# A two-layer hybrid trunk on eight cores: merge by halves, attention from kept products, sums on VectorE, a third feed-forward set, transfers reordered

### Which function is being tuned?

```python
for l in range(DEPTH):
    h = rms_norm(x, mix_norm_g[l])
    a, gl, u_pool, g_conv, g_pool = jnp.split(h @ w_in[l], split_at, axis=-1)
    yc = causal_dwconv(a * jax.nn.sigmoid(gl), conv_dw_w[l]) + conv_dw_b[l]   # 31 taps
    yc = jax.nn.silu(layer_norm(yc, conv_ln_g[l], conv_ln_b[l])) @ w_conv_out[l]
    zp = multiscale_pool(u_pool)
    yp = jnp.einsum("bsgc,gcd->bsgd", zp, w_pool_grp[l]).reshape(b, s, d) * pool_scale[l]
    merged = jax.nn.sigmoid(g_conv) * yc + jax.nn.sigmoid(g_pool) * yp
    x = x + merged @ w_out[l]
    q = (rms_norm(x, xattn_norm_g[l]) @ w_q[l]).reshape(b, s, 4, 256)
    k, v = jnp.split(mem_n @ w_kv[l], 2, axis=-1)          # 256 memory tokens
    pr = jax.nn.softmax(jnp.einsum("bshd,bmhd->bhsm", q, k) / 16, axis=-1)
    x = x + jnp.einsum("bhsm,bmhd->bshd", pr, v).reshape(b, s, d) @ w_o[l]
    up = causal_dwconv(rms_norm(x, ffn_norm_g[l]) @ w_up[l], ffn_dw_w[l])     # 3 taps
    gate, val = jnp.split(up, 2, axis=-1)
    x = x + (jax.nn.gelu(gate) * val) @ w_down[l]
return rms_norm(x, final_norm_g)
```

### What was edited?

- Attention. In a first half two products are computed from the memory: QK, the query weights times the keys (1024 x 256 for each head), and VO, the values times the output weights (256 x 1024 for each head). Scores are then H times QK, and the output is the softmax weights (normalized, P) times VO. Both products are stored to DRAM (`keep`) and in the second half read back through the ring in place of the query and output weights. The sum of the exponentials over the two memory tiles is formed on VectorE ahead of one denominator matmul.
- Merge: all channels of s = 0, then all of s = 1, in place of both s for each channel; the output projection follows without its interleaved first part.
- The sums of squares of the next half's x are added on VectorE, and one matmul replaces eight; the squares are spread differently.
- Feed-forward: three sets of accumulators and inputs in place of two; the gelu of a pair stands behind the next pair's evictions; three chunks stand ahead of the statistics sum in place of two.
- Transfers: the finished output of a half is stored behind the gathers of the next mixer; the next half's x is loaded in pieces as its places come free. In the first stage x comes over two queues, and the first two weight blocks come in quarters, consumed in another order.

Lines that only leave the old attention, and ScalarE's and VectorE's counterparts of plain shape, are cut.

```diff
     if hf == 0:
-        names += ["kv0", "kv1", "kv2", "kv3"]
-    names += ["wq0", "wq1", "woa0", "woa1"]
+        names += ["kv0", "kv1", "wq0", "wq1", "kv2", "kv3", "woa0", "woa1"]
+    else:
+        names += ["qk0", "qk1", "vo0", "vo1"]
     for gi in range(3):
...
-        put("wq%d" % j, kblock(inp["w_q"][l], r(512 * j, 512 * (j + 1))))
+        put("wq%d" % j, kblock(inp["w_q"][l].T[512 * j:512 * (j + 1)], r(1024)))
...
-    F = [sb("F%d" % k, 1040, F32) for k in range(4)]
+    LNB = sb("LNB", 1, F32)
+    F = [sb("F%d" % k, 1040, F32) for k in range(6)]
+    UBX = [sb("UB%d" % k, 1056, BF16) for k in range(2)]
...
+        def unit_sum(u, s):
+            ps = claim(("usum", u, s), ("uln", u, s))
+            w.wait_ge(*at("usadd", u, s, 7))
+            mm(ps[:], ONESK[:], H(7, s), True, True).then_inc(sems[done("g_sum", "usum", u, s)], 1)
...
-            for c in range(8):
-                for s in range(2):
+            for s in range(2):
+                for c in range(8):
...
-                if c < 5:
-                    gate(22 + 2 * c)
-                    gate(23 + 2 * c)
+                    if c < 5:
+                        gate(22 + 2 * c + s)
...
-            pss = [claim(("wo", i, oc, 0), ("xadd", "wo", i, oc, 0)) for oc in range(3)]
-            for kc in range(8):
-                w.wait_ge(*at("mg", i, kc, 0))
-                for oc in range(3):
-                    ins = mm(pss[oc][:], blks[0][:, kc * 512 + oc * 128:kc * 512 + (oc + 1) * 128], half(MG[kc], 0), kc == 0, kc == 7)
-                    if kc == 7:
-                        ins.then_inc(sems[done("g_res", "wo", i, oc, 0)], 1)
-            for k in range(3, 16):
+            for k in range(16):
...
+
+            def memory(kind, c):
+                blk = landed(i, "kv%d" % (c // 4 + 2 * (kind == "v")))
+                ps = claim((kind, i, c), (kind + "c", i, c))
+                for kc in range(8):
+                    w.wait_ge(*at("memn", b, kc))
+                    col = kc * 512 + c % 4 * 128
+                    ins = mm(ps[:, 0:MEM], blk[:, col:col + 128], MEMN(kc), kc == 0, kc == 7)
+                ins.then_inc(sems[done("g_attn", kind, i, c)], 1)
+
+            def query_keys(j, m):
+                blk = landed(i, "wq%d" % j)
+                ps = claim(("qk", i, j, m), ("qkc", i, j, m))
+                for hh in range(2):
                     for dc in range(2):
+                        w.wait_ge(*at("kc", i, 4 * j + 2 * hh + dc))
+                        col = (2 * hh + dc) * 1024 + m * 128
+                        ins = mm(ps[:, hh * MEM:(hh + 1) * MEM], blk[:, col:col + 128], KT[4 * j + 2 * hh + dc], dc == 0, dc == 1)
+                ins.then_inc(sems[done("g_attn", "qk", i, j, m)], 1)
+
+            def value_out(ch, hd, mc):
+                blk = landed(i, "woa%d" % ch)
+                ps = claim(("vo", i, ch, hd, mc), ("voc", i, ch, hd, mc))
+                for dc in range(2):
+                    w.wait_ge(*at("vc", i, 2 * hd + dc))
+                    col = (2 * hd + dc) * 512
+                    ins = mm(ps[:], VT[2 * hd + dc][:, mc * 128:(mc + 1) * 128], blk[:, col:col + 512], dc == 0, dc == 1)
+                ins.then_inc(sems[done("g_attn", "vo", i, ch, hd, mc)], 1)
+
+            def scores(hd, s, mc):
+                blk = landed(i, "qk%d" % (hd // 2)) if hf else QK[hd // 2]
+                ps = claim(("sc", i, hd, s, mc), ("ex", i, hd, s, mc))
+                for kc in range(8):
+                    w.wait_ge(*at("H", n, s, kc))
+                    if hf == 0:
+                        w.wait_ge(*at("qkc", i, hd // 2, kc))
+                    col = kc * 512 + hd % 2 * 256 + mc * 128
+                    ins = mm(ps[:], blk[:, col:col + 128], H(kc, s), kc == 0, kc == 7)
+                ins.then_inc(sems[done("g_attn", "sc", i, hd, s, mc)], 1)
+
+            def denom(hd, s):
                 ps = claim(("den", i, hd, s), ("rln", i, hd, s))
+                w.wait_ge(*at("es", i, hd, s))
+                mm(ps[:], ONES1[:], SQ[hd][:], True, True).then_inc(sems[done("g_attn", "den", i, hd, s)], 1)
 
             def out(oc, s):
...
+                blk = landed(i, "vo%d" % (oc // 4)) if hf else VO[oc // 4]
                 ps = claim(("woa", i, oc, s), ("xadd", "woa", i, oc, s))
                 for kc in range(8):
+                    if hf == 0:
+                        w.wait_ge(*at("voc", i, oc // 4, kc // 2, kc % 2))
+                    w.wait_ge(*at("p", i, kc // 2, s, kc % 2))
                     col = kc * 512 + oc % 4 * 128
+                    ins = mm(ps[:], blk[:, col:col + 128], half(PB[kc], s), kc == 0, kc == 7)
                 ins.then_inc(sems[done("g_res", "woa", i, oc, s)], 1)
...
+            if hf == 0:
+                for c in range(8):
+                    memory("k", c)
+                    if c == 5:
+                        norm_sum(n, 1)
+                used_up(i, "kv0", "k", i, 3)
+                used_up(i, "kv1", "k", i, 7)
+                for j in range(2):
+                    for m in range(8):
+                        query_keys(j, m)
+                    used_up(i, "wq%d" % j, "qk", i, j, 7)
+            for hd in range(4):
+                for mc in range(2):
+                    scores(hd, 0, mc)
+                    if hf == 1 and hd == 1 and mc == 0:
+                        norm_sum(n, 1)
+                if hd > 1:
+                    denom(hd - 2, 0)
+                if hf == 0:
+                    memory("v", 2 * hd)
+                    memory("v", 2 * hd + 1)
+            for hd in range(4):
+                for mc in range(2):
+                    scores(hd, 1, mc)
+                denom(*((hd - 2, 1) if hd > 1 else (hd + 2, 0)))
...
+                for k in range(16):
+                    value_out(k // 8, k % 8 // 2, k % 2)
...
             claim_sums(n + 1)
+            for k in range(16):
                 out(k % 8, k // 8)
+                if k < 2:
+                    denom(2 + k, 1)
                 if k == 9:
                     norm_sum(n + 1, 0)
...
             chunk("fg", 0, 0)
             chunk("fv", 0, 0)
+            chunk("fg", 1, 0)
             norm_sum(n, 1)
-            chunk("fg", 1, 0)
             chunk("fv", 1, 0)
+            chunk("fg", 2, 0)
+            chunk("fv", 2, 0)
...
-            for p in range(2, 15):
+            chunk("fg", 2, 1)
+            chunk("fv", 2, 1)
+            for p in range(3, 15):
...
-                if ahead and 5 <= k <= 8:
-                    unit_sums(u + 1, 0, (2 * k - 10, 2 * k - 9))
-                if ahead and 13 <= k:
-                    unit_sums(u + 1, 1, (2 * k - 26, 2 * k - 25))
+                if ahead and k in (8, 10):
...
 
             if i == 0:
+                for c in range(1, 8, 2):
+                    h.dma_start(out=XT[0][c], in_=xT[0, c * 128:(c + 1) * 128, 0:ST]).then_inc(sems["xt%d_0" % c], 16)
...
                 ln_mean(q)
                 ln_scale(q)
+            if l == 0 and u > 0:
...
             if has_mem(i):
                 mb = mem_batch(i)
                 w.wait_ge(*at("mrs", mb))
...
             u, l, b, hf = place(i)
             n = 3 * i + 1
+
+            def exp_sum(hd, s):
+                e = 2 * (hd + 4 * s) % 8
+                for mc in range(2):
+                    w.wait_ge(*at("ex", i, hd, s, mc))
+                tt(SQ[hd][:], EB[e], EB[e + 1], ALU.add).then_inc(sems[done("v_attn", "es", i, hd, s)], 1)
 
             def weighted(hd, s):
+                for mc in range(2):
                     w.wait_ge(*at("rd", i, hd, s))
+                    tt(half(PB[2 * hd + mc], s), EB[2 * (hd + 4 * s) % 8 + mc], F[hd][:, 0:ST], ALU.mult).then_inc(sems[done("v_attn", "p", i, hd, s, mc)], 1)
+
+            def value_out(ch, hd):
+                w.wait_ge(*at("vo", i, ch, hd, 1))
+                h.tensor_copy(out=VO[ch][:, (2 * hd + 1) * 512:(2 * hd + 2) * 512], in_=psum("vo", i, ch, hd, 1)).then_inc(sems[done("v_attn", "voc", i, ch, hd, 1)], 1)
+
+            if hf == 0:
+                apply(n, 1, range(8))
+                exp_sum(0, 0)
+                exp_sum(1, 0)
+            else:
+                exp_sum(0, 0)
+                apply(n, 1, (0, 1))
+                exp_sum(1, 0)
+                apply(n, 1, range(2, 8))
+            for t in range(2, 8):
+                exp_sum(t % 4, t // 4)
+                weighted((t - 2) % 4, (t - 2) // 4)
+            if hf == 0:
+                for k in range(8):
+                    value_out(k // 4, k % 4)
+            for k in range(16):
                 residual("woa", i, n + 1, k)
+                if k < 2:
+                    weighted(2 + k, 1)
                 if 9 <= k <= 12:
                     apply(n + 1, 0, (2 * k - 18, 2 * k - 17))
...
+                        for ns, c in NEXT_SQUARES[k - 1]:
+                            unit_add(u + 1, ns, (c,))
                     if 9 <= k <= 12 and i < last:
                         unit_apply(u + 1, 0, (2 * k - 18, 2 * k - 17))
```

(171 more changed lines are left out.)

281 lines of the change are left out of this document (125 added, 156 removed).

### What does the profiler show before the change?

How to read it: one execution, slowest core, us unless ns; L and a number is a source line. 1 busy time by engine, 2 the same in 40 slices (tenths; PEclk the granted TensorE clock), 3 DMA queues, 4 the chain that set the end, 5 groups by cost and what they waited for, 6 DMA issues and landing times.

```text
span 3964.2 us, 55386 instructions; the slowest of 8 cores (3924.4 to 3964.2 us)
## 1 busy us (share of the span) xinstructions
PE 3814.7 (96%) x18176; PEld 1783.0 (45%) x18176; DVE 2523.8 (64%) x3336; ACT 1917.3 (48%) x3803; POOL 190.1 (5%) x379
## 2 busy tenths in 40 slices
PE   6999999999899999999989999999999999999998
PEld 2444454444444445444444444544444444454443
DVE  3648665487555875559665486564966559655677
ACT  3546444464444644455444564444644455453544
POOL 1000010000000000000010000100000000000000
PEclk9999999999999999999999999999999999999999
DMA  7644363534852346334474524534347424353342
GB/s 136 128 86 70 67 106 65 88 68 72 176 116 52 62 77 118 58 58 75 104 141 107 94 56 80 99 71 86 70 105 145 102 56 74 65 114 57 59 78 72
DMA packets 108804, 348.11 MB, mean 88 GB/s; under 512 B 11888, under 2 KB 46960, under 8 KB 83952
## 3 DMA queue, kind: packets, MB, share of 16 engines
q0 software_dynamic: 41760, 275.11, 39.3%
q1 hardware_dynamic: 66768, 69.46, 6.2%
HBM read 586.05 MB, written 16.78 MB: 152 GB/s over the span
## 4 chain that ended last, share of the span: by engine, by line
PE 83%; DVE 6%; DMA 3%; issue 3%; ACT 3%; SPq 1%; DVEq 0%; ACTq 0%; POOLq 0%; POOL 0%
PE ps L418 83%; DMA AR<-AR 2%; DVE X L1101 2%; DVE H L1104 1%; DMA AR<-xT 1%; DVE SQ L1101 1%; ACT RS L795 1%; DVE F L1104 1%; DVE F L1101 1%; ACT AR L795 1%; ACT L795 1%; SPq L1482 0%; DVE X L1104 0%; ACT SQ L795 0%; DMA RING<-wst 0%
## 5 line engine op out<-in xcount | busy, mean ns | idle before, releaser
L418 PE MATMUL ps<-H,RING 128*128 128x512 bf16 x10240 | 2250.4, 380 | 19.0 <-DMA RING<-wst 15.2
L418 PEld LDWEIGHTS ps<-H,RING 128*128 128x128 bf16 x10240 | 1003.4, 98 | 1225.2 <-issue 34.8
L418 PE MATMUL ps<-AR,RING 128*128 128x512 bf16 x4864 | 1077.0, 382 | 29.1 <-DVE F L1101 29.0
L795 ACT ACTIVATE AR<-ps 128x512 bf16<-128x512 f32 (+1 forms) x1040 | 585.7, 598 | 559.7 <-PE ps L418 550.4
L1104 DVE SCALAR_TENSOR_TENSOR F<-AR,VEC,F 128x1024 f32<-128x1024 bf16 (+1 forms) x552 | 665.9, 1234 | 146.8 <-ACT F L795 146.8
L418 PEld LDWEIGHTS ps<-AR,RING 128*128 128x128 bf16 x4864 | 477.3, 98 | 614.1 <-issue 51.7
L1101 DVE TENSOR_TENSOR X<-ps,X 128x512 f32<-128x512 f32 x512 | 342.5, 686 | 303.0 <-PE ps L418 302.6
L795 ACT ACTIVATE SQ<-X 128x512 bf16<-128x512 f32 x384 | 240.6, 629 | 562.1 <-DVE X L1101 558.8
L795 ACT ACTIVATE GB<-F 128x1024 bf16<-128x1024 f32 (+1 forms) x216 | 205.3, 965 | 380.1 <-DVE F L1104 380.0
L1382 POOL DMA_DIRECT2D RING<-wst x280 | 149.9, 535 | 3448.2 <-PE ps L418 3409.0
L1104 DVE SCALAR_TENSOR_TENSOR H<-X,VEC,RS 128x512 bf16<-128x512 f32 x320 | 221.2, 746 | 112.1 <-ACT RS L795 112.1
(11 more groups left out here) (79 smaller groups left out, 1906.9 us busy)
## 6 DMA issues: line engine op xcount, KB each, us to landing
RING<-wst POOLq DMA_DIRECT2D x184, 1024.0 KB, 9.8
RING<-wst POOLq DMA_DIRECT2D x64, 704.0 KB, 6.8
RING<-wst POOLq DMA_DIRECT2D x32, 768.0 KB, 6.8
AR<-AR SPq DMA_DIRECT2D x256, 64.0 KB, 4.6
X<-xT SPq DMA_DIRECT2D x64, 256.0 KB, 12.1
yT<-X SPq DMA_DIRECT2D x64, 256.0 KB, 18.6
AR<-xT SPq DMA_DIRECT2D x40, 256.0 KB, 8.1
WX<-wst POOLq DMA_DIRECT2D x8, 1280.0 KB, 16.3
```

Of the source, the lines that this page charges most:

```text
L418: return h.matmul(ps, lhsT=lhsT, rhs=rhs, start=start, stop=stop)
L795: return h.activation(out=out, in_=in_, func=func, **kw)
```

### How long did it take before?

| what | before |
|---|---|
| time, median of 3 runs (lowest to highest) | 3962.04 us (3961.54 to 4283.68) |
| the profiled execution: time, span of the slowest core | 3965.82 us, 3964.2 us |
| spans of the cores | 3924.4 to 3964.2 us |
| granted TensorE clock, by core | 0.989 to 0.993 |
| TensorE matmuls: busy, count | 3814.7 us (96%), 18176 |
| VectorE busy, ScalarE busy | 2523.8 us (64%), 1917.3 us (48%) |
| DMA on the slowest core | 348.11 MB, mean 88 GB/s |
| chain that ended last: TensorE, VectorE, DMA, issue, ScalarE | 83%, 6%, 3%, 3%, 3% |

### Faster or slower?

The kernel now needs 5.0% less time.

The change made the kernel faster: 3763.62 us against 3962.04 us, medians of four and of three runs; the ratio is 0.9497, 95% interval 0.9479 to 0.9516. The profiled execution took 3762.52 us, its slowest core 3760.9 us; the cores lie between 3754.7 and 3760.9 us, where before they spread from 3924.4 to 3964.2, and their granted clocks are 0.997 and 0.998 (before 0.989 to 0.993).

The account below looks back on a forecast made before the run. The prediction took TensorE to bound the kernel, busy 3814.7 us of a 3964.2 us span. Its sum was 3962 - 68 (work) - 85 (waits) + 14 (new waits) = 3823 us, range 3785 to 3872.

Parts of the forecast that it names:

- Fewer matmuls in attention: Attention: 72 fewer matmuls per second half, -63 us over four; wide ones swapped for narrow in first halves, +4 us.
- the sums on VectorE: Sums moved to VectorE: 42 matmuls taken off TensorE, -9 us.
- The merge: Merge by halves: its first half is ready long before the output projection, so of 31.0 us wait, -24 us.
- Statistics sums, squares, start: Statistics sums get more matmuls ahead, -16 us; at the start, quartered weights and two x queues -12, later squares -4.
- Gathers behind stores: Gathers of convolution input stand behind stores in the queue three times; with the stores later, -29 us.
- New waits: Estimated +14 us: 16 evictions of first product tiles, H of attention's second half, kept products' 4 MB writes before feed-forward.
- The other side: TensorE waits only move, to exponentials, H and late x loads, returning 60 us: about 3890; chances 0.11 within 2%, 0.02 slower.

### Why was the prediction wrong, and where it was right?

The prediction had the direction right and stopped short: it forecast 139 us off 3962 and the kernel came out 198 below it, at 3763.62, outside the range of 3785 to 3872. The main cause of the measured outcome is that TensorE, busy 96% of the time before, got less work and almost no waits: on the slowest core 84 us less work at full clock (103.5 us less busy time, less 19.8 us of clock), 100 us less waiting (137.9 to 38.0 us), and 20 us that it no longer spends at half clock behind its waits. The largest single part is attention: put alone into the kernel before, it took 92 us off (68.7 us of work, the rest shorter waits).

**Fewer matmuls in attention: right, priced too low.** The prediction took 59 us for attention (63 off in the second halves, 4 back in the first) and 9 for the sums on VectorE. Attention alone took 68.7 us of busy time off at equal clock. The gap is the narrow matmul: the prediction priced 256 columns at 0.13 us, from the row of the memory projections before (33.8 us for 256). In three of the four first halves, 32 of these 64 matmuls had run in part at half clock, right behind a wait of 2.7 to 2.9 us, and took 4.9 to 5.3 us instead of 3.7; after, 512 of them take 59.8 us and the products' 256 take 28.6, 0.112 to 0.117 each. For the 512 narrow ones that the change adds, 0.02 us each is 10 us. A row's total is a price only where the clock was full.

**The half clock behind waits: missing from the sum.** This is the step that failed most: the sum counted each wait as long as the trace shows it, and put the slow work behind it at nothing. But TensorE's granted clock fell from 1.0 to 0.5 (2.4 to 1.2 GHz) around many of them and stayed there for some microseconds of work: 12 matmuls in 4 us behind one merge where 20 fit. The lost busy time is 24.6 us before and 4.8 after, so the missing term is 19.8 us; with it the forecast would have been 3803 us, inside the stated range but still 40 above the time measured. That the idleness causes it was shown by filling the waits of the kernel before with matmuls that nothing reads: the same waits, more work, and 22 us less time, with 3.2 us of lost clock. The Trainium skill, page "TensorE: Matmul & The Clock Gate", section "Part 1: The HAM clock gate", says that a gate passes the array's clock at half rate, 1.2 instead of 2.4 GHz, unless TensorE has been busy lately; the trace agrees (granted 0.5 and 1.0).

**The merge: right, and worth twice its term.** The prediction gave 24 us. All 31.0 us of wait went, and with it the half clock behind six of the eight merges, 11.5 us. With the merge put back by channel in the changed kernel the time rose by 46 to 50 us: 30.9 us of wait, and half clock behind all eight merges, 18.5 us.

**Statistics sums, squares, start: right, too cautious.** The waits for the statistics were put down for 16 us and lost 23.3; attention alone accounts for 13.5 of it. Start and squares were put down for 16 and lost 22.3 (first weights 15.2 to 7.2, squares 27.5 to 13.2); how much each move at the start gave was not measured alone.

**Gathers behind stores: right, in size and in cause.** The prediction took 29 us from storing later; 27.1 went. Its reason shows in the times from issue to landing of the first four gathers, 64 KB each: 13.7 to 19.7 us before, with 14 stores of 256 KB just ahead in the queue, and 2.1 to 2.2 us in the changed kernel, with none. With six stores put ahead of them in the changed kernel they took 5.2 to 7.7 us, which TensorE's other work covered, and no time was lost (3763.23 and 3764.68 us). With x loaded late, as before, and no store ahead they took at most 2.4 us; with late x and 14 stores ahead they took 6.7 to 17.6 us, and 18.6 us of TensorE's wait returned. So the delay grows with the stores ahead, and six of them cost nothing here; whether 14 would cost as much with x early was not tried. The Trainium skill, page "DMA: Bandwidth & Descriptors", section "Queues, rings and completion order", says that descriptors of one queue are consumed in ring order on each DMA engine; the landing times are in line with that.

**New waits: did not come.** The prediction added 14 us for evictions, H of the second tile and the stored products. All new kinds of wait together are 3.4 us. The products' stores take 16.2 us each to land (median), and no wait of TensorE is put down to them.

**The other side.** The prediction named the return of 60 us of waits at other places as the way to about 3890 us (its own terms give 3883). They did not return, though one part of that fear was well aimed: with the next x loaded late, as before, the sums on VectorE make TensorE wait 28.7 us and the kernel takes 32 us more. As far as these runs show, the sums pay only beside the earlier loads.

The terms add up: 15.7 us more work taken off than forecast (10 of it the narrow price; the other 5 were not traced to a cause), 19.8 us of clock, 10.6 us of new waits that did not come, and 18.3 us more of the old waits gone, 64.4 us in all, against 203.3 us between the two spans less 139. All four errors point the same way, so none hid another.

The third feed-forward set has no visible share: in the middle of the feed-forward TensorE was already busy 20.00 of 20 us at full clock before. It was not run alone.

### What carries over to other kernels?

Where TensorE is the bound, a wait can cost more than its length, because the work behind it can run at half clock: here 31 us of waits of up to 3.8 us each cost 46 to 50. Add that to the sum, and read prices of matmuls only from stretches at full clock. A saved wait is worth looking for even at 96% busy: here 100 of the 203 us between the spans, and 20 more of clock. A part that looks free, like a sum moved to another engine, can depend on another part of the same change, here the earlier loads of x; try the parts with and without each other.

### What did the runs show of the hardware that was not expected?

- Not every wait of about 3.6 us is followed by the half clock: at the ends of the eight merges before, it came behind six, and with the merge put back into the changed kernel behind all eight. It also came behind three waits of 2.7 to 2.9 us.
- A transfer's landing depends on what was put into its queue before it: a 64 KB gather landed 2.1 to 2.4 us after its issue with no store ahead, 5.2 to 7.7 us behind six stores of 256 KB, and 6.7 to 19.7 us behind 14. The 26.29 us in which 14 stores were issued are for the most part SyncE's waits for VectorE's results: one issue took 0.33 us in the median, the longest 3.7 us.
- The spread of the cores goes with their waits for the gathers. Before, this wait was 2.5 us on the fastest core (span 3924.4 us) and 31.1 us on the slowest (3964.2). The spread of 40 us shrank to 6 us in the changed kernel; with the merge's waits put back it was 9 us, with late x and 14 stores ahead 26 us.
